# Moving the modulation pieces and the normalisation steps inside the first attention of a two-layer hybrid backbone

### Which function is being tuned?

```python
for l in range(2):
    mod_lat = silu(c) @ w_ada[l] + b_ada[l]          # 1024 -> 6*1024, six vectors per stream
    mod_ctx = silu(c_ctx) @ w_ada[l] + b_ada[l]
    h = rms_norm(x, norm1_g[l]) * (1 + sc1) + sh1    # the same for ctx with its own vectors
    q1, q2, k1, k2, v, uf, uc = split(h @ w_in[l])   # 4 heads, qk 64 wide, v 128 wide
    # latent queries see 2048 latent + 256 context keys; context queries only the 256 context keys
    p = softmax(q1 @ k1.T / 8) - lam * softmax(q2 @ k2.T / 8)
    o = rms_norm(p @ v, subln_g) * (1 - lam_init)
    y = concat(o, fourier_mix(uf), conformer_conv(uc)) @ w_out[l]
    x = x + g1 * y
    x = x + g2 * swiglu(rms_norm(x, norm2_g[l]) * (1 + sc2) + sh2)
return rms_norm(x, final_g)                          # layer 2 has no context output
```

### What does the change do?

In the first layer SCALE, NORM, ROOT and LAST come one step later (12, 16, 18, 20 in place of 11, 15, 17, 19), and for the context tile six steps more; the second layer keeps its places. The modulation pieces go to steps 3 and 8 of an even tile (0 and 11 before) and step 5 of an odd one (6 before). Their number, their computation and everything else stay.

```diff
-SCALE_AT, NORM_AT, ROOT_AT, LAST_AT = 11, 15, 17, 19
+SCALE_AT, NORM_AT, ROOT_AT, LAST_AT = (12, 11), (16, 15), (18, 17), (20, 19)
+CTX_LATER = 6
 TAPS_AT = ((0, 3, 4, 5, 6, 7, 8, 9, 14, 15, 16, 17), (4, 5, 6, 8, 9, 14, 15, 16))
 NWA = 3
 MODS0 = 4
-MOD_AT = ((0, 11), (6,))
+MOD_AT = ((3, 8), (5,))
...
-            pend.extend([[SCALE_AT, ("SCALE", tn)], [NORM_AT, ("NORM", tn)], [ROOT_AT, ("ROOT", tn)], [LAST_AT, ("LAST", tn)]])
+            late = CTX_LATER if len(att_tiles(l)[tn][2]) == NCB else 0
+            pend.extend([at[l] + late, (what, tn)] for at, what in ((SCALE_AT, "SCALE"), (NORM_AT, "NORM"), (ROOT_AT, "ROOT"), (LAST_AT, "LAST")))
```

### What does the profiler show before the change?

The page is one execution under the profiler, slowest core; times in us unless marked ns, Lnnn a source line. Parts: engine busy times, 40 slices in busy tenths (PEclk is TensorE's granted clock), DMA queues, the critical chain, the costliest instruction groups (busy, mean ns, idle before and its releaser), DMA issues.

```text
span 2360.9 us, 38635 instructions; the slowest of 8 cores (2334.2 to 2360.9 us)
## 1 busy us (share of the span) xinstructions
PE 2148.7 (91%) x13964; PEld 926.9 (39%) x13964; DVE 1304.3 (55%) x1768; ACT 1093.2 (46%) x1396; POOL 180.4 (8%) x193
## 2 busy tenths in 40 slices
PE   1899789899899999999994999999989999999996
PEld 1345233232444545545441443222234444444442
DVE  1454687888455444444453555777773543344447
ACT  2464688789565111111112657999974711111115
POOL 2222000000200000000002230000010000000000
PEclk8999899999999999999996999999999999999998
DMA  9811755432633032031029102000027033203103
GB/s 171 149 54 20 116 91 101 80 64 64 175 125 54 1 54 44 11 54 15 14 93 221 71 19 46 29 28 29 28 104 196 1 54 54 38 17 54 28 1 143
DMA packets 90904, 160.00 MB, mean 68 GB/s; under 512 B 4312, under 2 KB 73440, under 8 KB 85856
## 3 DMA queue, kind: packets, MB, share of 16 engines
q0 software_dynamic: 77456, 73.93, 21.0%
q1 hardware_dynamic: 13264, 83.60, 10.0%
HBM read 213.48 MB, written 17.97 MB: 98 GB/s over the span
## 4 chain that ended last, share of the span: by engine, by line
PE 78%; ACT 6%; DMA 6%; issue 4%; DVE 4%; POOL 1%; another core or an unknown queue 0%; ACTq 0%; DVEq 0%; SPq 0%; POOLq 0%
PE ps L854 26%; PE ps L870 14%; PE ps L646 10%; PE ps L632 6%; PE ps L583 5%; PE ps L831 4%; PE ps L660 3%; PE ps L614 2%; ACT arena L1017 2%; DMA arena<-rcp 2%; DMA arena<-w_ada 2%; PE ps L595 2%; PE ps L543 1%; PE ps L606 1%; DMA rcp<-arena 1%
## 5 line engine op out<-in xcount | busy, mean ns | idle before, releaser
L854 PE MATMUL ps<-arena 128*128 128x512 bf16 (+1 forms) x3168 | 659.3, 369 | 10.2 <-ACT arena L1126 10.2
L1017 ACT ACTIVATE arena<-ps 128x1024 bf16<-128x1024 f32 x580 | 560.9, 1023 | 84.9 <-PE ps L632 82.5
L1126 ACT ACTIVATE arena<-ps 128x512 f32<-128x512 f32 (+1 forms) x198 | 113.0, 573 | 806.6 <-PE ps L854 806.5
L854 PEld LDWEIGHTS ps<-arena 128*128 128x128 bf16 x3168 | 310.5, 98 | 350.0 <-issue 17.1
L1410 DVE TENSOR_TENSOR arena<-ps,arena 128x512 bf16<-128x512 f32 (+1 forms) x198 | 130.7, 662 | 497.4 <-PE ps L854 480.5
L646 PE MATMUL ps<-arena 128*128 128x512 bf16 x1160 | 351.7, 390 | 4.7 <-DVE arena L1320 4.1
L870 PE MATMUL ps<-arena 128*128 128x512 bf16 (+1 forms) x1584 | 338.5, 368 | 6.8 <-DVE arena L1426 5.4
L1426 DVE SCALAR_TENSOR_TENSOR arena<-ps,s_modT,arena 128x512 f32<-128x512 f32 (+1 forms) x432 | 302.8, 719 | 42.8 <-PE ps L870 13.3
L1314 DVE SCALAR_TENSOR_TENSOR arena<-arena,s_vT 128x1024 f32<-128x1024 bf16 (+1 forms) x300 | 317.4, 1118 | 0.0
L632 PE MATMUL ps<-arena 64*128 64x256 bf16 x2320 | 230.5, 278 | 39.6 <-ACT arena L1017 36.6
L870 PEld LDWEIGHTS ps<-arena 128*128 128x128 bf16 x1584 | 152.8, 98 | 183.5 <-issue 23.2
(11 more groups left out here) (110 smaller groups left out, 1477.2 us busy)
## 6 DMA issues: line engine op xcount, KB each, us to landing
arena<-w_ffn POOLq DMA_DIRECT2D x30, 1024.0 KB, 15.3
arena<-w_ada POOLq DMA_DIRECT2D x24, 1024.0 KB, 10.2
arena<-rcp SPq DMA_DIRECT2D x34, 512.0 KB, 3.8
arena<-xT SPq DMA_DIRECT2D x8, 2048.0 KB, 14.0
arena<-xs SPq DMA_DIRECT2D x8, 2048.0 KB, 12.7
arena<-w_in POOLq DMA_DIRECT2D x18, 512.0 KB, 47.6
arena<-dft SPq DMA_DIRECT2D x6, 1453.5 KB, 12.1
xs<-arena SPq DMA_DIRECT2D x4, 2048.0 KB, 7.3
```

Of the source, the lines that this page charges most:

```text
L854: ins = e.matmul(u.ap[:, 0:W], lhsT=wb[:, k, jj * 128:(jj + 1) * 128], rhs=h2T[:, k, t0:t0 + W], start=(k == 0), stop=(k == KD - 1))
L1017: e.activation(out=Ebufs[n_s % NE], in_=ps.pair(u.bank), func=AF.Exp, scale=0.125).then_inc(u.emptied, 1)
L1126: e.activation(out=sgs[n_u % 2][:, 0:W], in_=u.ap[:, 0:W], func=AF.Silu).then_inc(u.emptied, 1)
```

### How long did it take before?

| what | value |
|---|---|
| time, median of 3 runs | 2364.51 us (2363.93 to 2364.58) |
| span of the profiled execution, slowest core | 2360.9 us |
| spans of the eight cores | 2334.2 to 2360.9 us |
| PE busy | 2148.7 us, 91% |
| DVE busy | 1304.3 us, 55% |
| ACT busy | 1093.2 us, 46% |
| PE share of the chain that ended last | 78% |

### Faster or slower?

New time over old: 0.9909, so faster.

The time fell from 2364.55 us (median of 4 runs) to 2346.73 us (median of 4 runs, 2343.93 to 2348.26), by 17.8 us. The ratio is 0.9909 with a 95% interval of 0.9886 to 0.9932.

What follows compares the result with a forecast made beforehand. The prediction took PE to bound the first attention, its idle time being what can be won. Gains of 9 and 7 us less a cost of 4 us made 12 us, from 2364.5 to 2352.5 us; it predicted 2353 us, range 2343 to 2362.

Steps and rivals of the forecast that it cites:

- PE's standing still in the first attention: PE bounds the first attention; its idle time can be won, as tile 2 takes 33.5 us against 19.8 us without pieces.
- About 9 of the 10.0 us: Tile 2, behind the context tile: about 9 us of PE's 10.0 us wait for the piece's copy comes back.
- two pieces: The prediction's count of modulation pieces in tile 2 before the change, a tile of 33.5 us.
- About 7 of the 9.7 us: First attention: about 7 us of PE's four smaller waits for the piece's copy, 9.7 us together, comes back.
- the sum itself: Whole kernel: gains of 9 and 7 us less a cost of 4 us give 12 us, so 2352.5 us.
- The late SCALE of the context tile: Next tile: SCALE and LAST just ahead of TAKE, NORM near MOD; costs 2 us per context tile, 4 us together.
- long landed: Claim that the context tile's SCALE, moved into the next tile, comes when its reciprocal has long landed.
- The other side: 1 MB loads from steps 3, 5, 8 delay SCALE in some 14 tiles, over 1 us each: 2371 us; slower, chance 0.09.
- The cause named: DVE in tile 2: two SCALEs close together, the second waits 5.66 us for its reciprocal, the piece's copy behind it.

### Why was the prediction right in direction and range, and short in size?

The main cause is this. DVE (VectorE) multiplies a tile's output by the reciprocals of its row sums (SCALE). A tile's reciprocal goes through DRAM and comes back by a 512 KB load, and in the first attention 1 MB loads of the modulation weights run beside it. On the slowest core its load lands in 5.4 us there (median; 3.8 to 5.4 us over the eight cores), and in 3.7 us (3.5 to 3.9 us) when those loads are cut to an eighth. DVE waited for it, on the slowest core between 240 and 680 us (us in total, times, longest us):

```profile
DVE arena L1272 <- DMA arena<-rcp: 26.4, 8, 5.7
```

The order of before put the copy of a modulation piece or the square that NORM (PE's sum of the square) needs behind that wait, so that PE stood still at PSUM bank 7. The longest waits stand behind a context tile, as the reciprocals have one buffer in SBUF: the load for the context tile (line 1585) is issued only when the SCALE ahead (line 1272) has read the buffer.

```profile
263.68 1.23 DVE L1272 TENSOR_TENSOR arena<-arena 128x1024 f32<-128x1024 f32 x1 [2.72 <-DMA arena<-rcp]
264.99 0.32 SPq L1585 DMA_DIRECT2D arena<-rcp  x1
```

The SCALE that waited for it started at 272.61 us, 7.6 us after that issue; over the eight cores it was 3.7 to 8.3 us (mean 6.3 us), and 3.5 to 4.2 us with the small loads.

The change leaves the loads as they are and moves the work, so that by the time DVE comes to a SCALE the reciprocal has mostly landed, and what PE needs next is mostly not behind it. DVE's waits for the reciprocal fell from 23.8 to 4.6 us (256 to 600 us, mean of the cores). With the loads cut to an eighth and nothing moved (the modulation vectors are then other numbers), they fell to 7.3 us, the time fell by 1.15% (interval 0.09 to 2.2%) and the tiles of the first attention by 18.7 us, against 0.91% and 13.4 us for the change. So the order of before is costly because of the large loads beside it. The new order with small loads, and a second buffer for the reciprocals, were not run; what these would give is not shown.

On the slowest core of the profile before, the times from reciprocal to reciprocal add up to the result: tiles 2 and 3, with the first context tile's SCALE in them, went from 55.6 to 49.9 us, tiles 4 to 8 from 114.2 to 104.9 us, tiles 11 and 12, behind the second context tile, from 50.2 to 46.3 us, the rest from 120.3 to 121.7 us. That is 17.6 us before rounding, and the time fell by 17.8 us. Part of this agreement is luck: on the mean of the eight cores the same tiles gave 13.4 us, and what lies outside them differs by some 11 us from core to core.

Point by point:

- *PE's standing still in the first attention is what can be won.* Right on the slowest core, where the span less these tiles is 2016.7 us before and 2016.9 us after.
- *About 9 of the 10.0 us of PE's wait for the copy behind the context tile's SCALE come back.* The wait is gone; tile 2 gave 7.0 us on that core, and tiles 2 and 3 together 5.7 us, where the forecast's 9 us less its cost of 2 us is 7 us. (Of the "two pieces" in tile 2 before, one was computed and copied ahead of its first reciprocal.) Part of the price of such a wait is the clock. The granted clock in 250 to 290 us was a mean of 0.83 before and 0.91 after, and right behind the wait of 10.0 us four score products took 0.61 us, against 0.39 us ahead of it.
- *About 7 of the 9.7 us of four smaller waits for the copy.* Too small for that core: all of them are gone, and tiles 4 to 8 gave 9.3 us on it. On the mean of the cores they gave 5.5 us. With the pieces moved alone these tiles went from 110.4 to 104.4 us.
- *The step that failed is the sum itself: a term was missing.* It counted only PE's waits for the piece's copy. NORM's waits for SCALE, 5.5 us on the slowest core and 8.8 us on core 3, one of them 7.2 us behind the second context tile, were left out. For that context tile the forecast had only a cost of 2 us; tiles 11 and 12 gave 3.9 us on the slowest core, and this difference of 5.9 us is as large as what the sum fell short by.
- *The late SCALE of the context tile costs 2 us at each of the two, 4 us together, by the next TAKE.* Right in kind, and near in size, but not in its premise that the late SCALE finds its reciprocal "long landed": it still waited 2.75 us on core 7. With only the context tile later, tiles 3 and 12 rose by 1.3 and 2.1 us, and in the whole change they are 3.5 and 2.3 us above the same kernel without the context tile's six further steps; PE's wait for TAKE rose from 3.9 to 10.5 us. What the prediction did not see is how near this comes to what the six steps gain: without the six steps the sum of the tiles is only 2.4 us longer, since 8.7 us in tiles 2 and 11 stand against 5.8 us in tiles 3 and 12.
- *The other side: loads that start while the reciprocals travel make every SCALE wait (2371 us).* The slower landing came, the waits mostly did not. The median landing of the reciprocal's load rose from 4.5 to 5.3 us on the mean of the cores (240 to 500 us; on core 7 it fell from 5.4 to 4.6 us), yet DVE's waits for it fell, as each SCALE comes later. Where the context tile's SCALE was left at its place, the price is seen: with the pieces moved alone 8.7 to 11.4 us passed from the issue of its load to the SCALE that waited for it (mean 10.4 us, against 6.3 us before), and with all but the six further steps 8.2 to 12.1 us.
- *The cause named was the order on DVE.* That is half of it. The prediction took the 5.66 us wait for the reciprocal as given, and did not ask what made it long and unequal from core to core. Before, the same tiles took 328.6 us on one core and 344.2 us on another; after, 323.4 to 326.5 us. The slowest core sets the time, so the narrower spread is worth 4.3 us beyond the mean's 13.4 us in these two profiles. The spans of all the runs behind the ratios bear this out: the slowest core was 7.9 us above the mean of the cores before (34 runs) and 4.1 us above it after (12 runs).

What stays open: PE's short waits for the exponential rose from 13.4 to 18.8 us. They are at 18.0 to 18.8 us (mean of the cores) in every run with the pieces at 3, 8 and 5 and at 12.6 to 13.6 us in every other, so they come with the pieces' new places. Why they do is not known, and no other places were run. Nor is it shown which of two ways the large loads delay the small one, by sharing the DMA engines or by traffic in HBM.

### What carries over to other kernels?

A load on which an engine's program order depends can be delayed by large loads that run beside it, and by a different amount on each core (here to medians of 3.8 to 5.4 us, from 3.5 to 3.9 us). Give it its landing time under load, not when idle, before the instruction that waits for it, and put what another engine needs ahead of that instruction and not behind it. Look also at when such a load can be issued: with one buffer it waits for the reader ahead. Where several placements cure the same stall, their gains don't add (18.3 us apart, 13.4 us together), and cutting the suspected load alone shows how much of the cost hangs on it (18.7 us here).

### What did the runs show of the hardware?

A 512 KB reload of the reciprocal, broadcast from 4 KB in DRAM, landed in 3.7 us beside 128 KB loads and in 5.4 us beside 1 MB loads (medians on one core; over the cores 3.5 to 3.9 us and 3.8 to 5.4 us, and up to 6.6 us with the pieces' loads at their new places). The longest single wait of DVE for it was 10.34 us, with the whole change but for the context tile's six further steps. The loads cost PE next to nothing where nothing that it needs stands behind the reciprocal: an even and an odd tile of 4 to 7, with three pieces, took 21.3 + 20.5 = 41.8 us with 1 MB loads in the new order, and 19.9 + 21.7 = 41.6 us with 128 KB loads in the old one. A wait of 10 us on PE also took the clock with it: the stretch of 260 to 280 us had a mean granted clock of 0.73 on that core, so part of it ran at the lower of the two levels, 1.2 and 2.4 GHz. In 5 us stretches it was 1.00 in 260 to 265 us, 0.50 from 270 to 280 us and 1.00 again from 285 us. The same was seen behind a shorter wait: with the small loads PE waited 2.8 us, from 261.7 to 264.5 us on this core, and the granted clock in 265 to 270 us was 0.50.
